# A two-layer diffusion backbone on one core: where the modulation tiles of both layers stand in the order before the first expert gather

### What is the reference?

```python
ada_ctx = (jax.nn.silu(c_ctx[None, :]) @ w_ada[l] + b_ada[l])[:, None, :]
ada_lat = (jax.nn.silu(c) @ w_ada[l] + b_ada[l])[:, None, :]
...
sh1, sc1, g1, sh2, sc2, g2 = jnp.split(ada, ADA_CHUNKS, axis=-1)
h = modulate(x, sh1, sc1)
proj = h @ lw["w_in"]
...
mix = jnp.concatenate([a_out, f_out, n_out, p_out], axis=-1) @ lw["w_out"]
x = post_norm(ALPHA * x + g1 * mix, lw["ln1_g"], lw["ln1_b"])
h2 = modulate(x, sh2, sc2)
ff = peer(h2, lw["peer_wq"], lw["peer_k1"], lw["peer_k2"], lw["peer_u"], lw["peer_v"])
x = post_norm(ALPHA * x + g2 * ff, lw["ln2_g"], lw["ln2_b"])
```

### Which lines change?

Four things move, and the sums computed stay the same.

1. In stage 0 the in-projection follows ada tiles 0 to 7 at once, with tiles 8 to 11 in its second half. Tiles 12 to 15 stand beside attention, 16 to 19 beside the out-projection, 20 to 23 behind the query and key scores of head 0 (`ADA_PLACES`). The gate matmuls of the experts go behind them too (`gate2`).
2. Tiles 0 to 11 of layer two (`EARLY`) follow directly, still ahead of the query of head 1 and of pick 0. Tiles 12 to 23 stay beside turn 1, one every 10 picks where there was one every 5. `ada` and `ada_raw` get a copy per layer.
3. 9 tiles can be in flight where there were 7, for the first 36 tiles. The tiles of layer two and all behind them use the 3 ring slots.
4. POOL loads the biases first and the other small tensors after the fourth ada row. The first norm's weights load later. POOL waits for all 24 ada rows of layer one before the first gather. `cand2` shares memory with `same`.

```diff
@@ -29,7 +29,7 @@
 EPS = 1e-6
 WT = 256
 RING = 3
-DEEP, SHALLOW = 7, 28
+DEEP, SHALLOW = 9, 36
 U_SLOTS, V_SLOTS = 7, 6
 BEHIND = 6
 COLS = 4
@@ -40,6 +40,9 @@
 BIASES, SMALLS, CACHES = 2, 13, 4
 TABLES = [1, 2]
 PARTS = [(0, 8), (8, 12), (12, 20), (20, 24)]
+EARLY, EARLY_PARTS = 12, 2
+
+ADA_PLACES = [-40, -35, -30, -25, -20, -15, -10, -5, 15, 17, 19, 21, 36, 41, 46, 51, 59, 61, 62, 63, 76, 78, 80, 82]
 
 SH1, SC1, G1, SH2, SC2, G2 = (KC * i for i in range(6))
 
@@ -64,11 +67,11 @@
 
 def ada_at(l, i):
 
-    if l == 0 and i >= PARTS[3][0]:
-        return START[0] + 59 + i - PARTS[3][0]
     if l == 0:
-        return START[0] - 40 + 5 * i if i < PARTS[0][1] else START[0] + 6 + 3 * (i - PARTS[0][1])
-    return BASE[1] + 6 + 5 * i
+        return START[0] + ADA_PLACES[i]
+    if i < EARLY:
+        return START[0] + 84 + 2 * i
+    return BASE[1] + 6 + 10 * (i - EARLY)
 
 
 def col_count(l, i):
@@ -91,13 +94,14 @@
         self.modulate = START[s] + 3
         self.proj = START[s] + 2 * self.nb + 2
         self.qk = self.proj + self.pitch * 2 * self.nb + 1
-        self.gate = self.proj + self.pitch * self.units
+        self.gate = self.proj + self.pitch * self.units + (4 if s == 0 else 0)
         self.att = self.gate + 4 + 2 * self.nb
         self.att_len = max(self.pitch * len(self.jobs) + 6, 2 * SIDES)
         self.out = self.att + self.att_len
         self.out_pitch = 1 if self.c else self.pitch
         self.post = self.out + self.out_pitch * OUT_T * self.nb
         self.query = self.post + 3 * (self.nb - 1) + 6
+        self.gate2 = START[0] + 88 if s == 0 else self.query + 2
 
     def unit(self, j, i):
         return sum(2 if t in (T_NQ, T_NK) else self.nb for t in range(j)) + i
...
@@ -345,8 +349,8 @@
         best_i = sb("best_i", [P, NB, 2, HEADS, TOPK], U32)
         scr = sb("scr", [P, 4, P])
         cand = sb("cand", [P, TOPK * TOPK])
-        cand2 = sb("cand2", [P, TOPK * TOPK])
         same = sb("same", [P, 2, TOPK, TOPK])
+        cand2 = same[:, 0].rearrange("p i j -> p (i j)")
         pos = sb("pos", [P, TOPK], U32)
         pos_ij = sb("pos_ij", [P, 2, TOPK], U32)
         pos_f = sb("pos_f", [P, 2, TOPK])
@@ -447,8 +451,8 @@
             i = slot_of(n)
             if i < RING:
                 return ring[:, i]
-            rows = (u_rows, v_rows)[(i - RING) // 2]
-            a = 2 * ((i - RING) % 2)
+            rows = (u_rows, v_rows)[(i - RING) // 3]
+            a = 2 * ((i - RING) % 3)
             return rows[:, a:a + 2, :].rearrange("p a (b n) -> p (a b) n", n=WT)
 
         def row(rows, n):
...
@@ -541,6 +552,9 @@
                     else:
                         sp.wait_ge(mo_ready, outs_before(ws) + (wj + 1) * PLANS[ws].nb)
                 if kind == "ada" and s == 1 and j == 0:
+                    sp.wait_ge(col_done, col_count(0, PARTS[0][1] - 1) + 1)
+                    load_bias(sp, 1)
+                if kind == "ada" and s == 1 and j == EARLY:
                     sp.wait_ge(small_used, 1)
                     load_small(sp, 1)
                     load_caches(sp, 1)
@@ -557,6 +571,8 @@
             nc.gpsimd.memset(silu_c[:], 0.0).then_inc(silu_zero, 1)
             nc.gpsimd.iota(iota16[:], [[1, TOPK]], base=0, channel_multiplier=0,
                            allow_small_or_imprecise_dtypes=True).then_inc(iota_ready, 1)
+            load_bias(pool, 0)
+            pool.wait_ge(row_done, 4)
             load_small(pool, 0)
             pool.dma_start(dftC[:], ins["const_dft_channel"]).then_inc(tables_in[0], 16)
             pool.wait_ge(row_done, PARTS[1][1] + 2)
@@ -584,6 +600,7 @@
                 nc.gpsimd.indirect_dma_start(row(v_rows, n), None, table_v,
                                              bass.IndirectOffsetOnAxis(idx[:, turn % NB, k:k + 1], 0)).then_inc(v_landed[row_slot(n, V_SLOTS)], 16)
 
+            pool.wait_ge(row_done, ADA_T)
             for n in range(TOTAL + BEHIND):
                 if n < TOTAL:
                     gather_u(n)
...
@@ -825,11 +842,13 @@
                             pass
                 yield T_.query + 2
                 query(s, 0)
-                yield T_.query + 3
-                act.wait_ge(mo_free, outs_before(s + 1))
-                gates(c)
-                yield T_.query + 9
-                weights_exp(bs[0], 0)
+                for at_ in sorted((T_.gate2 + 1, T_.query + 9)):
+                    yield at_
+                    if at_ == T_.gate2 + 1:
+                        act.wait_ge(mo_free, outs_before(s + 1))
+                        gates(c)
+                    else:
+                        weights_exp(bs[0], 0)
 
             def late(s):
 
...
@@ -1101,6 +1120,7 @@
                 yield T_.query + 10
                 shares(bs[0], slice(0, 1))
                 st.take(h2_ready, nb)
+                yield max(T_.gate2 + 2, T_.query + 10)
                 st.take(gate_ready)
 
             def late(s):
...
@@ -1312,6 +1332,9 @@
                 for j in range(IN_T):
                     for i in range(2 if j in (T_NQ, T_NK) else nb):
                         yield T_.proj + T_.pitch * u
+                        if u == 0 and s == 1:
+                            pe.wait_ge(row_copied, ADA_T + EARLY)
+                            pe.wait_ge(col_copied, len(PARTS) + EARLY_PARTS)
                         if u == 0 and l > 0:
                             pe.wait_ge(row_copied, (l + 1) * ADA_T)
                         u += 1
...
@@ -1494,15 +1517,17 @@
                         ins_ = M.transpose(ps_turn[:, k * P:(k + 1) * P], hT[:, k, b * P:(b + 1) * P], ident[:])
                     st.give(ins_, turn_ready)
                 yield T_.query
-                pe.wait_ge(col_copied, len(PARTS) * (l + 1))
+                pe.wait_ge(col_copied, len(PARTS) * (l + 1) - (s == 0))
                 query(s, 0, 0)
                 yield T_.query + 1
                 query(s, 0, 1)
-                yield T_.query + 2
-                pe.wait_ge(ada_ready, len(PARTS) * l + 4)
-                gates(G2, c)
-                yield T_.query + 3
-                key_scores(s, 0)
+                for at_ in sorted((T_.gate2, T_.query + 3)):
+                    yield at_
+                    if at_ == T_.gate2:
+                        pe.wait_ge(ada_ready, len(PARTS) * l + 4)
+                        gates(l, G2, c)
+                    else:
+                        key_scores(s, 0)
 
             def late(s):
                 for h in range(1, HEADS):
```

More of the change, by code:

```diff
@@ L291, in program @@
         add_groups = sb("add_groups", [P, 2])
-        ada_raw = sb("ada_raw", [P, 146])
-        p_scale = ada_raw[:, 144:146]
-        ada = sb("ada", [P, 6 * KC, 2])
+        ada_raw = sb("ada_raw", [P, DEPTH, 146])
+        p_scale = ada_raw[:, :, 144:146]
+        ada = sb("ada", [P, DEPTH, 6 * KC, 2])
         gate = sb("gate", [P, 2, D])
@@ L461, in row, with cols_of @@
             return ring[:, i - slots, half:half + 4, :].rearrange("p k n -> p (k n)")
+        def cols_of(l, p):
+            return ps_cols[1 if l or p == 3 else 0]
         block = ctx.enter_context(nc.Block())
@@ L1251, in modulation @@
                         yield ada_at(l, i)
-                        if i == 0 and l > 0:
+                        if i in (0, EARLY) and l > 0:
                             pe.wait_ge(proj_free, st.given["proj_ready"])
@@ L1264, in modulation @@
                             yield ada_at(l, i) + 1
-                            if i == lo + 1 and p > 0:
+                            if i == lo + 1 and (p > 0 or l > 0):
                                 pe.wait_ge(col_copied, len(PARTS) * l + p)
-                            columns(i - 1)
+                            columns(i - 1, p)
                     yield ada_at(l, hi - 1) + 3
-                    columns(hi - 1)
+                    columns(hi - 1, p)
                     if p == 0:
```

47 lines of the change are left out of this document (24 added, 23 removed).

### Where does the old version spend its time?

The page is one execution under the profiler, slowest core; times in us unless marked ns, Lnnn a source line. Parts: engine busy times, 40 slices in busy tenths (PEclk is TensorE's granted clock), DMA queues, the critical chain, the costliest instruction groups (busy, mean ns, idle before and its releaser), DMA issues.

```text
span 2541.3 us, 23653 instructions
## 1 busy us (share of the span) xinstructions
PE 2037.0 (80%) x7075; PEld 1076.2 (42%) x7075; DVE 1635.3 (64%) x4009; ACT 649.1 (26%) x1600; POOL 1693.2 (67%) x1565
## 2 busy tenths in 40 slices
PE   6868988867877877788877798997687887777776
PEld 4655744634433332343443375555343443222222
DVE  0138678678766775544556876887977779644444
ACT  1214244131212111213321332533222112211111
POOL 1017666557766667787767766665777777777774
PEclk9778999989999999999999999998899999999999
DMA  9879999899999999999999999998999999999997
GB/s 311 266 233 394 391 392 381 318 349 404 394 395 395 396 396 398 401 390 404 405 396 390 401 390 387 398 370 300 362 391 391 406 374 369 376 408 409 409 409 297
DMA packets 361137, 955.95 MB, mean 376 GB/s; under 512 B 29312, under 2 KB 160916, under 8 KB 360756
## 3 DMA queue, kind: packets, MB, share of 16 engines
q0 software_dynamic: 222048, 807.00, 82.0%
q1 hardware_dynamic: 101780, 103.58, 12.1%
q10 hardware_dynamic: 37184, 43.86, 5.0%
HBM read 951.97 MB, written 2.36 MB: 376 GB/s over the span
## 4 chain that ended last, share of the span: by engine, by line
PE 33%; DMA 31%; POOL 15%; DVE 12%; issue 7%; ACT 1%; SPq 0%; DVEq 0%; ACTq 0%; POOLq 0%
DMA v_rows<-in_peer_v_dram,idx 24%; PE ps L1528 16%; POOL u_rows L575 7%; POOL v_rows L584 7%; PE ps L1281 4%; DMA ring<-in_peer_v_dram,idx 4%; PE ps L1330 3%; DVE u_rows L1164 3%; PE ps L1477 3%; DMA ring<-in_w_ada_dram 1%; PE ps L1325 1%; DMA u_rows<-in_peer_u_dram,idx 1%; PE ps L1260 1%; PE ps L1449 1%; PE ps L1423 1%
## 5 line engine op out<-in xcount | busy, mean ns | idle before, releaser
L1528 PE MATMUL ps<-v_rows,diag 128*128 128x512 f32 x2480 | 1214.3, 621 | 367.6 <-DMA v_rows<-in_peer_v_dram,idx 260.4
L1164 DVE CUSTOM_DVE_ANT_0 u_rows<-u_rows,h 128x1024 f32<-128x1024 f32 x693 | 845.0, 1226 | 451.9 <-DMA u_rows<-in_peer_u_dram,idx 441.8
L584 POOL DMA_INDIRECT v_rows<-in_peer_v_dram,idx x684 | 756.8, 1106 | 374.4 <-PE ps L1528 216.2
L575 POOL DMA_INDIRECT u_rows<-in_peer_u_dram,idx x693 | 754.6, 1089 | 330.1 <-issue 204.1
L1528 PEld LDWEIGHTS ps<-v_rows,diag 128*128 128x128 f32 x2480 | 451.1, 195 | 975.7 <-issue 827.4
L882 ACT ACTIVATE diag<-ident,weight 128x128 f32<-128x128 f32 x704 | 226.7, 390 | 526.5 <-DVE weight L1172 526.5
L873 ACT ACTIVATE gelu<-dots 128x4 f32<-128x4 f32 x192 | 39.5, 206 | 633.9 <-DVE dots L1164 630.0
L1528 PE MATMUL ps<-ring,diag 128*128 128x512 f32 x336 | 162.0, 613 | 45.8 <-DMA ring<-in_peer_v_dram,idx 35.8
L1281 PE MATMUL ps<-hT,q_tile 128*128 128x128 f32 (+1 forms) x1024 | 183.8, 335 | 3.6 <-DMA q_tile<-in_peer_wq_dram 3.6
L1281 PEld LDWEIGHTS ps<-hT,q_tile 128*128 128x128 f32 x1024 | 164.2, 199 | 37.7 <-issue 21.9
L1164 DVE CUSTOM_DVE_ANT_0 ring<-ring,h 128x1024 f32<-128x1024 f32 x75 | 91.7, 1225 | 59.0 <-DMA ring<-in_peer_u_dram,idx 58.0
(11 more groups left out here) (187 smaller groups left out, 1625.8 us busy)
## 6 DMA issues: line engine op xcount, KB each, us to landing
ring<-in_w_ada_dram SPq DMA_DIRECT2D x37, 1024.0 KB, 16.5
q_tile<-in_peer_wq_dram ACTq DMA_DIRECT2D x32, 1024.0 KB, 16.6
ring<-in_w_in_dram SPq DMA_DIRECT2D x23, 1024.0 KB, 18.2
ring<-in_w_out_dram SPq DMA_DIRECT2D x16, 1024.0 KB, 16.4
u_rows<-in_peer_u_dram,idx POOLq DMA_INDIRECT x693, 10.0
v_rows<-in_peer_v_dram,idx POOLq DMA_INDIRECT x684, 10.2
v_rows<-in_w_ada_dram SPq DMA_DIRECT2D x6, 1024.0 KB, 12.6
u_rows<-in_w_ada_dram SPq DMA_DIRECT2D x5, 1024.0 KB, 14.8
```

Of the source, the lines that this page charges most:

```text
L575: nc.gpsimd.indirect_dma_start(row(u_rows, n), None, table_u, bass.IndirectOffsetOnAxis(idx[:, turn % NB, k:k + 1], 0)).then_inc(u_landed[ ...
L584: nc.gpsimd.indirect_dma_start(row(v_rows, n), None, table_v, bass.IndirectOffsetOnAxis(idx[:, turn % NB, k:k + 1], 0)).then_inc(v_landed[ ...
L1164: V.tensor_tensor_reduce(out=row(u_rows, n), in0=row(u_rows, n), in1=h2[:, turn % NB, :], scale=1.0, scalar=0.0, op0=ALU.mult, op1=ALU.add ...
L1528: ins_ = M.matmul(ps_y[:, half * 512:(half + 1) * 512], diag[:, (adds_by(n) - 1) % DIAGS, :], row(v_rows, n)[:, half * 512:(half + 1) * 51 ...
```

### What were the times without the change?

| | before |
|---|---|
| median of 3 runs | 2543.86 us (2527.32 to 2547.3) |
| time of the profiled execution | 2543.33 us |
| its span, first to last instruction | 2541.3 us |
| busy share of the span: PE, DVE, POOL, ACT | 80%, 64%, 67%, 26% |
| DMA | 955.95 MB, mean 376 GB/s |
| of it the gathers' queue | 807.00 MB |
| instructions | 23653 |

### What was predicted before the run?

Full DMA engines were taken to bound the kernel from the first gather on, with holes and a busy PE ahead; -34.7 + 24.9 + 4 + 2 = -3.8 on 2543.33 gave 2539.5, stated 2540, range 2520 to 2562.

### Did it help?

The edit hardly moved the run time (+0.37%).

| | before | after |
|---|---|---|
| median of 12 runs | 2533.14 us (2524.61 to 2547.3) | 2542.68 us (2533.51 to 2547.53) |
| ratio of the medians, 95% interval | | 1.0037 [1.002, 1.0054] |
| profiled execution, its span | 2543.33, 2541.3 | 2545.81, 2543.7 |

The change costs 0.4%, about 9.5 us, where 3.8 us of gain were forecast. The three runs shown ahead of the prediction had a median of 2543.86; with nine more runs the median of before is 2533.14, so the profiled execution of before lies 10.2 above the median, and that of after lies 3.1 above its own. The two profiles therefore differ by 2.5 only, and the rest of the loss can't be seen between them.

What follows compares the result with a forecast made beforehand.

Steps and rivals of the forecast that it cites:

- so I state 2540: Final forecast: 2539.5 from the profiled execution's 2543.33, stated as 2540 because that execution lay 0.5 below the median.
- The start: Everything up to the first gather: savings at gate, attention and after, less the out-projection's added tiles; sum -5.3 us.
- The gate now follows directly on its last columns ... I charge 1.0: At the gate: an added wait through ACT and DVE, charged 1.0 us within a gate term of -4.5.
- Attention keeps four ada tiles: In attention: its DMA wait of 3.27 us goes, since nine tiles are in flight; -3.3 us.
- The block: Twelve early tiles before the first dot: nine tiles and eight gathers must load, so gathers restart 24.9 us later.
- Behind the restart: After gathers restart: a PE stall for head 2's query tile, +4, and in tiles loading alongside, +2 us.
- The stall for `q_tile`: PE waits for head 2's query tile near the first v rows, stalling POOL; +4 us, bounds 0 and 12.
- in tiles queued behind the block: Three in tiles of stage 1 now load beside the restarting gathers; +2 us, bounds 0 and 8.9.
- The give-back: Beside turn 1: twelve tiles fewer at 2.89 us each in the full DMA stream; -34.7 us.
- The rival that turn 1 does not get faster: Rival, 8%: u slots may run dry beside turn 1, half of the 34.7 us is lost; 2557 us.
- The block is covered: Rival, 22%: early tiles load ahead of gathers, dots restart near 201; -21 us, giving 2522.
- The slow rival: Rival, 15%: PE stalls for head 2's query tile at the first two v rows, slower from 7.8 us on; 2556.

Runs made afterwards that it cites:

- x_before_1: The unchanged kernel before, profiled a second time: 2532.24 us, first gather at 164.68.
- e6: The changed kernel plus 15 idle matmuls on PE around the gate of stage 0: 2533.01 us, ratio to before 0.9995.
- e11: e9 with six ada tiles moved a few places so that none stands between gate and attention: 2540.7 us, ratio to before 1.0024.
- e12: The changed kernel without early tiles and with 15 idle matmuls at the gate: 2526.89 us, ratio to before 0.9968.
- e9: The changed kernel with layer one's ada tiles at their old places and no early tiles: 2525.45 us, ratio to before 0.9962.
- e5: The changed kernel with nine tiles in flight for 45 tiles instead of 36, using u and v row slots: 2521.32 us, ratio to before 0.9956.
- e4: The changed kernel with head 1's query and key scores moved into the early block, behind its third tile: 2540.91 us, ratio to before 1.0032.
- e7: The changed kernel with layer one's tiles at old places and nine in flight for 45 tiles: 2509.82 us, ratio to before 0.9912.
- e10: e7 with head 1's query moved into the early block as in e4: 2511.98 us, ratio to before 0.9911.

### Why was the prediction wrong?

By the runs the change has three parts: the rest of it (nine in flight and what goes with that) **-9.6**, the places of layer one's tiles **+12.8**, the early block **+6.2**, the last not clear of noise. That they sum to +9.4, the ratio of after, follows from how they are taken; what the runs add is that places and block each cost the same with the other and without.

**The base.** The step that failed first is the sentence that the profiled execution lies 0.5 below the median, "so I state 2540". The three runs ranged over 20 us, one of them at 2527.32, and the profile was of one at the upper end: its attention had lost the clock behind a single DMA wait, which the second profile of the same kernel (x_before_1) lacks. Everything saved in that stretch was saved from a cost that was not there in the execution profiled near the median. Against x_before_1 the first gather of after is 9.9 later, not 5.3 earlier. That accounts for 7.1 of the 13.3 us of error: 10.2 less 3.1, the distances of the two profiled executions from their medians. That 2542.68 lies close to the stated 2540 is luck: the base was some 10 too high, and the change was priced 13 too low.

**The start: -5.3 forecast, -2.5 in the profiles.** The gate came at 78.88 (near 77 forecast), out-projection at 120.62 (119), key scores at 164.00 (162.5 as their end), first gather at 174.58 (171.8). The step "The gate now follows directly on its last columns ... I charge 1.0" priced the gaps there as idle time, which they hardly exceed: 0.37 and 0.60 ahead of the gate. What it left out is that PE's clock can fall there and stay down through attention. "Attention keeps four ada tiles" took the clock of attention as given. Between the two profiles this hardly shows, since that of before had lost its clock as well: attention became 3.6 shorter (3.3 forecast), and 1.6 of the missing 2.8 stand at the gate already. It shows against x_before_1, in the 9.9 above, and in e6, e11 and e12. The Trainium skill, page "TensorE: Matmul & The Clock Gate", section "A second HAM failure mode: psum-queue depth-cycling", says that a TensorE which idles briefly but often between groups of matmuls can keep falling back to its lower clock. The traces agree in part. In e11_gap the clock falls behind waits of 1.20, 0.83 and 1.01 us that e9 has not, but it then stays down instead of going to and fro; in after it falls behind 0.37 and 0.60, and in x_before_1 behind no such wait.

**The block: +24.9 forecast, +33.5 in the profiles.** The count of nine tiles and eight gathers and the rate were right (352 GB/s). Mis-sized by 8.6 were the start, 2.8 later as above, and the length: from first gather to u7 46.2 us instead of 40.4. PE used the first tile from the ring at 171.76, behind a wait of 1.57 for ACT at 171.22, and only then came a slot free: the DMA engines moved 15 GB/s from 170 to 175, where the forecast had them loading from 170.3, and 344 from 175 to 180. From there to 205 they were full (shares of 1.02 to 1.11), then at 0.93 and 0.97 up to 215, so the waits of 4.55, 3.82 and 1.67 that PE had for tiles are bytes in line and not its own pace. The last early tile was at 214.92 (near 208). The end behind it took 4.35 instead of 3.5, at the low clock (1.93 and 1.87), and the first dot came at 219.27 (211.0). That the loads could not start earlier is a matter of slots, as e5 shows.

**Behind the restart: +6 forecast, +6.7 in the profiles.** The stall for `q_tile` was priced at +4. In after PE waits 3.46 for it (5 to 12 was named as the sign), POOL then 6.23 for a v slot, and the shift grows by 4.6 between rows 7 and 16. So the wait is there, and near its price. But it is no cost that a new order saves: e4 takes it out of its place and pays 2.6 in the block, and the time does not move, though a change of 4 us either way would not stand out of the noise of these medians. The other 2.1 of the shift come up to row 136. They fit the in tiles queued behind the block (+2, up to 8.9), which no run moved alone.

**The give-back: -34.7 forecast, -36.6 measured** (+40.2 at n = 136 to +3.6 at n = 280). Right. The rival that turn 1 does not get faster is refuted.

**The sum by the profiles**: 33.5 + 6.7 - 36.6 = +3.6, and 1.3 less at the last row: +2.3 against -3.8. Of these 6.1 the block makes 8.6 and the part behind it 0.7; the give-back and the end take 1.9 and 1.3 off.

**The rivals.** "The block is covered" is wrong as written, since the dots restarted at 219. Its idea was right: with the hole filled by loads the kernel is 20 us faster (e5), though the way there was more slots and not the order of issue. That e5's 2521.32 is near its 2522 is luck: e5 lies 11.8 below before, where the rival had 21. The slow rival named a stall for the `q_tile` above 7.8 us; it was 3.46, and the kernel is slower by other causes.

**What stays open.** Which part of PE's pattern at the gate lets the clock fall: the gaps, or the few small matmuls between them. The runs vary both, and x_before_1 lost the clock without a gap. It is not fully determined either: one of twelve runs of after took 2533.51, one profile of the filled kernel had lost the clock by 91 us, those of e7 and e10 lost it at the old places, and that of e5 got it back in the middle of attention. How often each kernel loses it, single profiles can't tell.

### What carries over to other kernels?

Before costing a change to a stretch where PE waits for other engines by turns, look at the granted clock there and ask what keeps PE busy across the small steps: filler work that is taken away can cost far more than it weighs, here 13 us for tiles moved past one gate, 11 of which idle matmuls gave back. When the given runs of a kernel spread by more than the effect in question, find out first whether the profiled one is typical. And a hole in DMA traffic is only filled by loads that have somewhere to land: count the free slots at that time, not the bytes.

### What did the runs show of the hardware?

In after PE went to 1.2 GHz inside the gate's matmuls, behind waits of 0.37 and 0.60 us with narrow matmuls around them, and stayed there for over 30 us though it was busy 37.09 of 40 us. In e11_gap it went down behind waits of 1.20, 0.83 and 1.01 us that e9, which kept 2.4 GHz to the out-projection, does not have. In e5 the same small matmuls of attention did see the clock come back, at 107 us. Fifteen useless matmuls kept the clock up across the gate in all four profiles that have them and up to the out-projection in three, and made the changed kernel 10.6 us faster. One wait for a DMA stood right ahead of the fall in three profiles: 3.27 us in before, 2.50 in e7 and 2.23 in e10. In x_before_1 the clock fell at 106 with PE busy throughout. The runs of the kernel before spread from 2523 to 2552; that all of this spread is the clock was not shown.
